# Level products of a chunked recurrence as 64x32 tiles on alternating halves of the TensorE array

### What does this kernel compute?

```python
b = jnp.cumsum(lfc, axis=2)                      # chunks of 64 tokens
diff = b[:, :, :, None, :] - b[:, :, None, :, :]
decay = jnp.exp(jnp.where(causal[:, :, None], diff, -jnp.inf))
scores = jnp.einsum('bhtd,bhsd,bhtsd->bhts', qc, kc, decay)
out = (jnp.einsum('bhts,bhsv->bhtv', scores, vc)
       + jnp.einsum('bhtd,bhdv->bhtv', qc * jnp.exp(b), state))
```

### Which lines change?

Each level becomes eight matmuls where there were four: one for each chunk of 64 tokens, with that chunk's 64 columns stationary and its own 32 odd-block queries moving. Even chunks write partitions 0 to 63 of the bank, odd chunks partitions 64 to 127, both in the same 32 columns. The mask then covers 128x128 elements where it covered 128x256. The addition into `S` is split in two, one for each half of the partitions, since the columns of `S` differ between even and odd chunks. The lower half of the mask is copied once from columns 32 to 63 to columns 0 to 31.

```diff
-                        for i in range(TT):
-                            t = pe.matmul(bank[:, i * CHUNK:(i + 1) * CHUNK], xlev[:, u % 2, i * P:(i + 1) * P],
-                                          xv[:, i * nb:(i + 1) * nb, 1, :], start=True, stop=True)
+                        for ch in range(NCH):
+                            i, lo = ch // 2, CHUNK * (ch % 2)
+                            t = pe.matmul(bank[lo:lo + CHUNK, i * 32:(i + 1) * 32], xlev[:, u % 2, ch * CHUNK:(ch + 1) * CHUNK],
+                                          xv[:, ch * nb // 2:(ch + 1) * nb // 2, 1, :], start=True, stop=True)
                         t.then_inc(lev_done, 1)
...
-                sv = level_view(S[:], m)[:, :, 1, :]
                 gtmp = gtmps[u % 2]
-                own = gtmp.rearrange("p (n m) -> p n m", m=m)
-                TTe(gtmp.rearrange("p (i c) -> p i c", c=CHUNK), bank[:, 0:T // 2].rearrange("p (i c) -> p i c", c=CHUNK),
-                    lev_mask[:, u - 1, :].unsqueeze(1).to_broadcast([P, TT, CHUNK]), ALU.mult).then_inc(lev_masked, 1)
+                TTe(gtmp[:, 0:P].rearrange("p (i c) -> p i c", c=32), bank[:, 0:P].rearrange("p (i c) -> p i c", c=32),
+                    lev_mask[:, u - 1, 0:32].unsqueeze(1).to_broadcast([P, TT, 32]), ALU.mult).then_inc(lev_masked, 1)
                 dve.wait_ge(lev_masked, level(v, u, 6))
                 if u > 1:
                     dve.wait_ge(lev_kept, level(v, u - 1, 6))
-                TTe(sv, sv, own, ALU.add).then_inc(lev_kept, 1)
+                for ch in range(2):
+                    rows = slice(CHUNK * ch, CHUNK * ch + CHUNK)
+                    sv = S[rows].rearrange("p (i two n w m) -> p i two n w m", i=TT, two=2, w=2, m=m)[:, :, ch, :, 1, :]
+                    own = gtmp[rows, 0:P].rearrange("p (i n m) -> p i n m", i=TT, m=m)
+                    if m == 32:
+                        sv, own = sv[:, :, 0, :], own[:, :, 0, :]
+                    elif m == 1:
+                        sv, own = sv[:, :, :, 0], own[:, :, :, 0]
+                    t = TTe(sv, sv, own, ALU.add)
+                t.then_inc(lev_kept, 1)
...
+            link(pool.tensor_copy(lev_mask[CHUNK:P, :, 0:32], lev_mask[CHUNK:P, :, 32:CHUNK]))
```

### What did one profiled run look like?

How to read it: one execution, slowest core, us unless ns; L and a number is a source line. 1 busy time by engine, 2 the same in 40 slices (tenths; PEclk the granted TensorE clock), 3 DMA queues, 4 the chain that set the end, 5 groups by cost and what they waited for, 6 DMA issues and landing times.

```text
span 2816.0 us, 43641 instructions
## 1 busy us (share of the span) xinstructions
PE 2748.8 (98%) x15886; PEld 2424.7 (86%) x15886; DVE 1882.4 (67%) x2524; ACT 1063.4 (38%) x1428; POOL 101.9 (4%) x189
## 2 busy tenths in 40 slices
PE   5999999999999999999989999999999999999998
PEld 5788888888788888878868999999999998888886
DVE  7857777777765666545567788888888884334334
ACT  4344444444622222232343444444444443223223
POOL 0030000000000000002210000000000000000000
PEclk9999999999999999999989999999999999999999
DMA  9942222222277777726653443434343435523222
GB/s 360 314 120 73 79 77 77 76 82 81 62 216 211 214 214 218 209 97 225 227 162 108 128 131 104 130 104 130 104 130 104 129 91 195 215 97 98 97 97 105
DMA packets 454225, 400.80 MB, mean 142 GB/s; under 512 B 21595, under 2 KB 378226, under 8 KB 451456
## 3 DMA queue, kind: packets, MB, share of 16 engines
q1 hardware_dynamic: 430064, 340.83, 40.7%
q0 software_dynamic: 14176, 54.69, 5.5%
q10 hardware_dynamic: 9904, 4.26, 0.6%
HBM read 378.73 MB, written 20.99 MB: 142 GB/s over the span
## 4 chain that ended last, share of the span: by engine, by line
PE 93%; DVE 3%; DMA 1%; issue 1%; ACT 1%; SPq 0%; DVEq 0%; POOL 0%; ACTq 0%
PE acc_bank L622 19%; PE acc_bank L624 19%; PE acc_bank L623 19%; PE two_banks L622 3%; PE two_banks L624 3%; PE two_banks L623 3%; PE bank_pb L624 2%; PE bank_pb L622 2%; PE bank_pb L623 2%; PE bank_ta L622 2%; PE bank_tb L622 2%; PE bank_tb L624 2%; PE bank_ta L624 2%; PE bank_tb L623 2%; PE bank_ta L623 2%
## 5 line engine op out<-in xcount | busy, mean ns | idle before, releaser
L598 DVE TENSOR_TENSOR w_lo<-raw,w_hi 128x1024 fp32r<-128x1024 f32 x305 | 372.8, 1223 | 677.7 <-ACT w_hi L592 677.6
L592 ACT CAST w_hi<-raw 128x1024 fp32r<-128x1024 f32 x305 | 320.1, 1050 | 898.8 <-PE acc_bank L624 431.6
L622 PE MATMUL acc_bank<-h_hi,w_hi 128*128 128x512 f32 x1268 | 503.2, 397 | 6.5 <-DVE h_lo L1634 6.5
L624 PE MATMUL acc_bank<-h_hi,w_lo 128*128 128x512 f32 x1268 | 494.8, 390 | 0.0
L623 PE MATMUL acc_bank<-h_lo,w_hi 128*128 128x512 f32 x1268 | 494.4, 390 | 0.0
L622 PEld LDWEIGHTS acc_bank<-h_hi,w_hi 128*128 128x128 f32 x1268 | 238.7, 188 | 53.2 <-issue 6.5
L624 PEld LDWEIGHTS acc_bank<-h_hi,w_lo 128*128 128x128 f32 x1268 | 238.4, 188 | 50.6
L623 PEld LDWEIGHTS acc_bank<-h_lo,w_hi 128*128 128x128 f32 x1268 | 238.8, 188 | 47.0
L622 PE MATMUL acc_bank<-h_hi,s_hi 128*128 128x256 f32 x608 | 172.1, 283 | 0.0
L623 PE MATMUL acc_bank<-h_lo,s_hi 128*128 128x256 f32 x608 | 172.1, 283 | 0.0
L624 PE MATMUL acc_bank<-h_hi,s_lo 128*128 128x256 f32 x608 | 172.1, 283 | 0.0
(11 more groups left out here) (527 smaller groups left out, 6660.8 us busy)
## 6 DMA issues: line engine op xcount, KB each, us to landing
raw<-in_w_in_dram SPq DMA_DIRECT2D x148, 512.0 KB, 4.0
raw<-in_w_mod_dram SPq DMA_DIRECT2D x96, 512.0 KB, 4.4
raw<-in_w_ffn_up_dram SPq DMA_DIRECT2D x96, 512.0 KB, 4.4
raw<-in_w_ffn_down_dram SPq DMA_DIRECT2D x86, 512.0 KB, 3.6
raw_odd<-in_w_ffn_up_dram SPq DMA_DIRECT2D x76, 512.0 KB, 4.5
mods_low<-in_w_mod_dram SPq DMA_DIRECT2D x32, 512.0 KB, 9.7
raw<-in_w_out_dram SPq DMA_DIRECT2D x32, 512.0 KB, 4.3
y<-in_w_mod_dram POOLq DMA_DIRECT2D x64, 256.0 KB, 4.3
```

Source lines behind the costliest of these rows:

```text
L592: act.copy(w_pair(g, gp)[0][:], raw[n % RAW][:]).then_inc(hi_ready, 1)
L598: dve.tensor_tensor(w_l[:], raw[n % RAW][:], w_h[:].bitcast(F32), ALU.subtract).then_inc(lo_ready, 1)
L622: pe.matmul(o, stat[0], mov[0], start=start, stop=False)
L624: return pe.matmul(o, stat[1], mov[0], start=False, stop=stop)
```

### What were the times without the change?

| | |
|---|---|
| time, median of 3 | 2816.24 us |
| profiled execution, its own time | 2817.47 us |
| its span | 2816.0 us |
| PE busy | 2748.8 us (98%) |
| PEld busy | 2424.7 us (86%) |
| DVE busy | 1882.4 us (67%) |
| ACT busy | 1063.4 us (38%) |
| chain that ended last | PE 93%, DVE 3% |
| granted clock of TensorE, mean | 0.991 |

### Faster or slower?

Run time stayed within half a per cent, down by 0.33%.

The changed kernel takes 2807.14 us (median of 8 runs, 2805.54 to 2809.92) where the kernel before took 2816.66 us in the same comparison: a ratio of 0.9967, 95% interval 0.9956 to 0.9977. It is 0.33% faster, 9.5 us. The profiled execution, at 2809.92 us the longest of the eight, has a span of 2808.4 us.

The account below looks back on a forecast made before the run. TensorE was taken to bound the stretch with the levels: 48 x (16 x 0.058 - 0.855) = +3.5 us, with nothing counted for VectorE's extra addition, gave 2819.5 us, range 2805 to 2831.

Parts of the forecast that it names:

- TensorE bounds the stretch: In the stretch with the levels, TensorE is busy 556.13 of 558.00 us, so its time per level counts, 48 times.
- the load of the 128 stationary columns set the pace before: In the old levels, a record took 107 ns with 64 moving columns, against 114 ns with 128 at L772.
- the loads follow each other: In the changed levels, 16 records run one after another, about 53 ns each by columns, estimated at 58 ns: +3.5 us.
- The nearest row: L767, 64 rows, top and bottom in turn: 16 records in 1.09 us, 68 ns each, taken as nearest case.
- a floor: 68 ns as possible minimum for a load and matmul pair; a level would take 1.09 us, adding 11 us.
- The other side: In the levels, halves overlap at 40 ns a record, 0.64 us a level; 10 us earlier, 2806 us; faster by over 0.2%: 0.25.
- VectorE has 150 us to spare: In the levels' stretch, one more VectorE addition a level, at most 20 us less the halved mask's saving, counted as nothing.

### Why was the prediction wrong?

It was wrong on the side and on the size of one term: it forecast 2819.5 us, some 3.5 us more than before, and the kernel takes 2807.1 us, 9.5 us less than before. The main cause is that two 64-column tiles on different halves of the array load and multiply in the same 58 ns, so that a level takes 0.48 us instead of 0.84.

**That TensorE bounds the stretch, and that only its time for a level counts: right.** It is busy 554 of 558 us after the change, and seven of the eight heads became shorter by 1.59 us each, about three times the 0.52 us that a pair of levels saves (a head has three pairs).

**That the load of the 128 stationary columns set the pace before: right.** With 32 instead of 64 moving columns and the same 128 stationary ones (a kernel that leaves out the products of the odd chunks' queries), a pair of levels stayed at 1.93 us. The Trainium skill, TensorE: Matmul & The Clock Gate, step by step, has loading time scale with the column count. The runs agree, with 112 ns between loads of 128 columns and 58 ns between loads of 64 on the same half.

**That the loads follow each other, so that a record (one load with its matmul) costs about 58 ns: this step failed.** It is the term that was mis-sized. 58 ns is what a 64-column tile costs on one half, but the other half's tile loads and multiplies in the same 58 ns, so a record costs 29 to 30 ns and a level of 16 records 0.48 us where 0.93 was forecast. The order of the tiles shows that this is the cause: with the same tiles and all left-half ones ahead of the right-half ones, a pair of levels takes 1.69 us instead of 1.37, and the kernel 2813.6 us instead of 2807.1. Even then TensorE pairs some of them, where tiles of the two halves stand within a few records. The Trainium skill, TensorEngine Tiling (Array Packing), Key Properties, says that different tiles can load and multiply in parallel. The traces agree, with 7 ns between the starts of the two halves' loads.

**The nearest row was read too coarsely.** The matmuls with 64 rows, top and bottom half in turn, were counted at 1.09 us for 16 records, 68 ns each, and part of that was held to be possibly a floor. Their single records show couples 6 to 7 ns apart, 108 to 112 ns from couple to couple, 56 ns each at the most; the rest of the 1.09 us, about 0.2 us, stands at the two ends of the group. For the levels after the change, the way in costs about 0.1 us (0.32 us from the last projection matmul to the first record, where two projection matmuls are 0.22 to 0.23 us apart). At 128 stationary columns a load paces at 112 ns, so 56 ns each is full overlap of two, and there was no floor at 68: the tiles of half the load ran at 30. Taken with half the load, those matmuls would have given 56 / 2 = 28 ns.

**The other side, overlap of the two halves, was named with 40 ns a record and 10 us less: right in mechanism and direction.** That its 2806 us are so near the measured time is partly luck, since two errors cancel. A record is cheaper than that (30 ns, 0.48 us a level), so seven heads save 11.1 us; and the last head saves nothing, it became 1.9 us longer in the profiled execution.

**That VectorE has 150 us to spare, so that its extra addition costs nothing: right in seven heads, incomplete in the eighth.** VectorE's price for the mask and the additions of a level hardly moved (844 to 860 ns). But in the last head the levels hang on a chain of ScalarE and VectorE that did not become shorter. TensorE arrives earlier, waits 2.11 us instead of 0.62, and ran behind it at a granted clock of 0.50 for a while (741 to 747 us). With four of ScalarE's copies moved behind the weight cast in that head alone, the wait was gone, the clock stayed at 1.00 and the head took 69.56 us instead of 72.74. The wait is what costs: with 64 instead of 32 moving columns a tile the clock stayed at 1.00 behind a wait of 2.05 us, and TensorE still came to the end of its wait for the output's low part behind the head as late as in the changed kernel, 79.56 against 79.61 us from the start of the last head; without the wait it took 77.48. On the whole kernel the moved copies gave 2805.9 us against 2807.1, and the intervals overlap, so that gain is not shown.

### What carries over to other kernels?

A small fp32 matmul (here up to 64 moving columns) is paced by the load of its stationary columns; when the product has halves that nobody reads, cut the stationary operand to 64 columns and put neighbouring matmuls on different column halves, because tiles on different halves share the time (29 ns a record against 58 on one half here) and neighbours do so best: with one half's tiles all ahead of the other's a record cost 38 ns. Look for a pair of alternating matmuls in the trace and read the starts of single records, not the length of the group, before calling an interval a floor. Then look for the stage in which another engine's chain ends last: there the faster engine waits longer and may lose its clock as well.

### What did the runs show of the hardware beyond the expected?

- Tiles of the two halves needn't be neighbours to overlap: with all left tiles ahead of the right ones, right tiles started beside left ones from about the sixth record on, and the matmul records of one level's right half and the next level's left half alternate every 26 to 32 ns. By these starts the order of the program is not kept between halves. The Trainium skill, TensorE: Matmul & The Clock Gate, step by step, has matmuls stay in program order. The starts in this trace, whose matmul ends are modelled, show another picture; no run here settles which holds.
- The stream had room: on alternating halves, 64 moving fp32 columns a tile cost a pair of levels 0.03 us more than 32 did (1.40 against 1.37 us).
- The clock is not a fixed consequence of such a wait. With waits of 2.11 and 0.96 us in front of the last head's fifth and sixth level it fell from 1.00 to 0.50 (2.4 to 1.2 GHz), and with all left tiles ahead of the right ones it fell so with waits of only 1.48 and 0.70 us; with 64 moving columns a tile and waits of 2.05 and 0.92 us at the same place, it stayed at 1.00.
- On VectorE, halving a 128x256 operation to 128x128 took 132 off 418 ns, and 128 elements a partition on 64 partitions (the addition) cost as much as on 128 (the mask), 287 and 286 ns.
